# Gates of an encoder layer by Strassen's seven products over pairs of channel tiles, and the stages before them put in another order

**Profiler page.** One profiled execution on the slowest core, in us unless ns is written; L12 is line 12 of the kernel. 1 busy time (PEld: TensorE's weight loads), 2 busy tenths in 40 slices (PEclk: granted clock), 3 DMA queues, 4 the chain that ended last, 5 costly groups with the idle time before them and its releaser, 6 DMA issues.

```text
span 2450.3 us, 36044 instructions; the slowest of 8 cores (2438.0 to 2450.3 us)
## 1 busy us (share of the span) xinstructions
PE 2330.0 (95%) x14460; PEld 1189.7 (49%) x14460; DVE 833.0 (34%) x1368; ACT 974.2 (40%) x1165; POOL 51.9 (2%) x101
## 2 busy tenths in 40 slices
PE   5999998999999978799999999999989989999998
PEld 2444445777777633344444444444434434444443
DVE  2666573111100153522222221573244225323521
ACT  3666548999999835211111111222014003201400
POOL 1000000000000000000000000000000000000000
PEclk8999998999999989899999999999999999999999
DMA  9999605000010321355444456344534435343444
GB/s 187 176 186 184 117 5 119 28 27 27 18 24 14 70 35 35 56 90 84 81 69 69 82 109 153 69 69 70 86 70 86 72 66 103 70 77 73 91 103 137
DMA packets 27570, 201.53 MB, mean 82 GB/s; under 512 B 2960, under 2 KB 3216, under 8 KB 15120
## 3 DMA queue, kind: packets, MB, share of 16 engines
q0 software_dynamic: 13968, 153.26, 36.7%
q1 hardware_dynamic: 13440, 45.97, 5.9%
HBM read 344.09 MB, written 8.39 MB: 144 GB/s over the span
## 4 chain that ended last, share of the span: by engine, by line
PE 70%; ACT 19%; DVE 4%; DMA 3%; issue 3%; POOL 0%; DVEq 0%; ACTq 0%; POOLq 0%
PE psum L303 54%; ACT arena L810 18%; PE psum L752 15%; DVE arena L1110 2%; DMA arena<-wup 2%; DMA arena<-xT_all 1%; PE psum L329 1%; PE psum L306 1%; ACT L810 1%; PE psum L445 0%; DVE arena L1343 0%; DVE arena L1531 0%; DVE arena L1354 0%; DVE arena L1423 0%; DVE arena L1536 0%
## 5 line engine op out<-in xcount | busy, mean ns | idle before, releaser
L303 PE MATMUL psum<-arena 128*128 128x512 bf16 (+2 forms) x7844 | 1748.9, 377 | 90.6 <-DVE arena L1110 29.2
L303 PEld LDWEIGHTS psum<-arena 128*128 128x128 bf16 (+1 forms) x7844 | 745.1, 100 | 918.6 <-issue 142.2
L810 ACT ACTIVATE arena<-psum 128x1536 bf16<-128x1536 f32 (+4 forms) x568 | 600.3, 1181 | 1015.4 <-PE psum L752 515.6
L1110 DVE TENSOR_TENSOR arena<-arena,psum 128x512 f32<-128x512 f32 x392 | 269.1, 687 | 904.5 <-PE psum L303 730.7
L752 PE MATMUL psum<-arena 128*128 128x512 bf16 x1680 | 363.4, 379 | 5.4 <-DVE arena L1110 5.4
L810 ACT ACTIVATE arena<-arena 128x512 bf16<-128x512 f32 (+5 forms) x360 | 271.9, 766 | 242.6 <-DVE arena L1110 149.9
L1110 DVE TENSOR_TENSOR arena<-arena 128x512 f32<-128x512 f32 (+8 forms) x548 | 339.6, 659 | 59.3 <-DMA arena<-wup 24.2
L445 PEld LDWEIGHTS psum<-arena 128*128 128x128 bf16 x4096 | 260.5, 97 | 82.2 <-issue 1.9
L445 PE MATMUL psum<-arena 128*128 128x129 bf16 x4096 | 289.4, 219 | 0.3 <-ACT arena L810 0.3
L752 PEld LDWEIGHTS psum<-arena 128*128 128x128 bf16 x1680 | 164.2, 98 | 204.1 <-issue 6.3
L1282 DVE COPY arena<-psum 128x129 f32<-128x129 f32 x16 | 4.7, 292 | 393.3 <-PE psum L445 393.3
(11 more groups left out here) (45 smaller groups left out, 186.3 us busy)
## 6 DMA issues: line engine op xcount, KB each, us to landing
arena<-wp POOLq DMA_DIRECT2D x16, 2048.0 KB, 15.9
arena<-wup POOLq DMA_DIRECT2D x16, 2048.0 KB, 15.1
arena<-wdn POOLq DMA_DIRECT2D x16, 2048.0 KB, 15.3
arena<-xT_all POOLq DMA_DIRECT2D x30, 1024.0 KB, 13.0
arena<-wq SPq DMA_DIRECT2D x16, 512.0 KB, 14.2
arena<-xT_own SPq DMA_DIRECT2D x16, 512.0 KB, 3.5
arena<-wout POOLq DMA_DIRECT2D x4, 2048.0 KB, 17.8
arena<-xT_own SPq DMA_DIRECT2D x8, 1024.0 KB, 16.2
```

Source lines behind the costliest of these rows:

```text
L303: return pe.matmul(out, lhsT=lhsT, rhs=rhs, start=start, stop=stop)
L810: return act.activation(out=out, in_=in_, func=func, **kw)
L1110: return dve.tensor_tensor(out=out, in0=in0, in1=in1, op=op)
```

**Old kernel.**

| quantity | value |
|---|---|
| time, median of 3 | 2451.75 us |
| profiled execution | 2452.11 us |
| its span, slowest of 8 cores | 2450.3 us (2438.0 to 2450.3) |
| PE busy | 2330.0 us, 95% of the span |
| DVE busy | 833.0 us, 34% |
| ACT busy | 974.2 us, 40% |
| granted TensorE clock of the slowest core | 0.981 of full speed |

**Reference program.**

```python
h = rms_norm(x, norm_mix)
q, k, v, zg, qm, gate_logits = jnp.split(h @ w_in, SPLIT_IDX, axis=-1)   # gate_logits: 3 x 2048
q = apply_axial_rope(rms_norm(q, q_norm), cos, sin)
k = apply_axial_rope(rms_norm(k, k_norm), cos, sin)
y_attn = self_attention(q, k, v) @ w_attn_o          # 1024 -> 2048
y_gmlp = chunked_gmlp(gelu(zg), sgu_norm, w_spatial, b_spatial) @ w_gmlp_o   # 512 -> 2048
mem_n = rms_norm(mem, mem_norm)                      # 256 memory tokens
y_mem = memory_attention(qm, mem_n, w_mem_kv, mq_norm, mk_norm) @ w_mem_o    # 512 -> 2048
g_a, g_g, g_m = jnp.split(sigmoid(gate_logits), 3, axis=-1)
x = x + (g_a * y_attn + g_g * y_gmlp + g_m * y_mem) @ w_out
x = x + square(relu(rms_norm(x, norm_ffn) @ w_ffn_up)) @ w_ffn_down
```

**Change tried.** For channel tiles 2 to 15 the gates are computed two channel tiles and both token halves at a time. A gate's 2 x 2 block product (two halves of K by two channel tiles, two halves of K by two token halves) takes seven products of 8 matmuls in place of eight. For this VectorE forms three sums and two differences of the weight blocks of each pair, three sums and two differences of hT once, and combines three of the products into the blocks C11 and C22; C21 and C12 add up in PSUM alone. The branch projections of the four tiles follow each gate pair, and VectorE multiplies the four tiles after that. The weights are laid out so that a pair of channel tiles fills two ring buffers: the first two gates in one, the third gate and all branches in the other. There are 21 such pairs. Channel tiles 0 and 1 stay plain, and the first gates now stand between v's tiles.

Beside it, the memory's norm is computed under the attention from a copy of `mem` with the tokens on the partitions; the roots of the memory query, memory key and v norms become powers on GpSimd; the memory projections move up between u's tiles; the first scores are issued ahead of the seventh query tile's transposes; the very first products go by quarters of K across both token groups; in the MLP the squares of the plain tiles go to ScalarE and the sums are put in another order; the output is stored by channel tile instead of by four.

The core of the diff:

```diff
+    NGP = 21
+    TILES = [(1, 0), (0, 1), (0, 0), (1, 1)]
+    GPB = [(4, 5, 3), (0, 1, 2)]
+    g_sum = [B(188, [8, 512], BF16), B(196, [8, 512], BF16), B(4, [8, 512], BF16)]
+    ga_sum = [B(68 + 2 * i, [8, 128], BF16) for i in range(3)]
+    g_u = B(74, [512], F32)
+    gsp = [[B(44 + 8 * i + 2 * k, [512], F32) for k in range(4)] for i in range(2)]
+    accp = [B(60 + 2 * k, [512], F32) for k in range(4)]
+
+    def gate_blocks(P, br):
+
+        wv = ring_of(2 * P + br // 2).rearrange("p a (b c) -> p (a b) c", c=128)
+        o = 32 * (br % 2)
+        return wv[:, o:o + 8], wv[:, o + 8:o + 16], wv[:, o + 16:o + 24], wv[:, o + 24:o + 32]
+
+    def quarters(ap):
+        return ap[:, 0:8, 0:512], ap[:, 0:8, 512:1024], ap[:, 8:16, 0:512], ap[:, 8:16, 512:1024]
+
+    GB = lambda n: n % 2 if n >= 2 else 2 + n
...
-        def mem_stat():
-            w.wait_ge(sg("msq"), 4)
-            w.wait_ge(sg("at_cp"), 8)
-            for c in range(16):
-                i = mm(psum[:, 512 * 5:512 * 5 + 256], ones, msq[:, c], c == 0, c == 15)
-            i.then_inc(sg("mem_stat"), 1)
...
+        mem_proj(0, 0)
         p3_tr(6)
-        mem_stat()
         zu(4)
+        mem_proj(1, 0)
         p3_tr(7)
         zu(5)
-        mem_proj(0, 0)
+        k_mem_tr(0)
+        mem_proj(0, 1)
         zu(6)
-        mem_proj(1, 0)
+        k_mem_tr(1)
+        mem_proj(1, 1)
         zu(7)
...
+        zv_mm(3)
+        m_out(0)
+        zv_mm(4)
+        m_tr(0)
+        m_out(1)
+        zv_mm(5)
+        m_tr(1)
+        m_out(2)
         gate(0, 0)
+        zv_mm(6)
+        m_tr(2)
+        m_out(3)
+        zv_mm(7)
+        m_tr(3)
+        gate(0, 1)
+        zv_mix(0)
+        zv_mix(1)
+        m_out(4)
+        branch(0, 0)
+        gate(0, 2)
+        m_tr(4)
+        m_out(5)
         zv_mix(2)
         zv_mix(3)
-        m_out(4)
-        branch(0, 0)
-        gate(0, 1)
-        m_tr(4)
-        m_out(5)
-        gate(0, 2)
+        gate(1, 0)
+        branch(0, 1)
         m_tr(5)
         m_out(6)
         zv_mix(4)
         zv_mix(5)
-        branch(0, 1)
+        gate(1, 1)
         branch(0, 2)
-        gate(1, 0)
         m_tr(6)
         m_out(7)
         zv_mix(6)
         zv_mix(7)
         branch(1, 0)
-        gate(1, 1)
+        gate(1, 2)
         m_tr(7)
-        gate(1, 2)
         branch(1, 1)
         branch(1, 2)
-        for it in range(2, 32):
-            gate(it, 0)
-            branch(it, 0)
-            gate(it, 1)
-            branch(it, 1)
-            gate(it, 2)
-            branch(it, 2)
+        def gate_pair(P, br):
+            p = 3 * (P - 1) + br
+            a11, a12, a21, a22 = gate_blocks(P, br)
+            x11, x12, x21, x22 = quarters(hT)
+            bc_, bb, ba = GPB[p % 2]
+
+            def product(at, a, b, first):
+                for k in range(8):
+                    m = pe.matmul(bank(at), lhsT=a[:, k], rhs=b[:, k], start=first and k == 0, stop=k == 7,
+                                  skip_group_check=True)
+                m.then_inc(sg("pr"), 1)
+
+            w.wait_ge(ring_sem(2 * P + br // 2), ring_val(2 * P + br // 2))
+            w.wait_ge(sg("a_sum"), 5 * p + 3)
+            w.wait_ge(sg("b_sum"), 8)
+            if p == 0:
+                w.wait_ge(sg("m_on"), 8)
+                w.wait_ge(sg("mo_cp"), 8)
+                w.wait_ge(sg("gated"), 12)
+            if p == 1:
+                w.wait_ge(sg("sig"), 12)
+            w.wait_ge(sg("c22"), p - 1)
+            w.wait_ge(sg("sig"), 12 + 4 * (p - 2) + 2 if p >= 2 else 0)
+            product(bc_, ga_sum[0], g_sum[0], True)
+            product(bb, ga_sum[1], x11, True)
+            product(ba, ga_sum[2], x22, True)
+            w.wait_ge(sg("b_dif"), 8)
+            w.wait_ge(sg("f_t"), p + 1)
+            product(bb, a22, x21, False)
+            w.wait_ge(sg("b_dif"), 16)
+            w.wait_ge(sg("f_u"), p + 1)
+            product(ba, a11, x12, False)
+            w.wait_ge(sg("a_sum"), 5 * p + 5)
+            w.wait_ge(sg("sig"), 12 + 4 * p + 1)
+            w.wait_ge(sg("b_sum"), 24)
+            product(bb, a12, g_sum[1], False)
+            w.wait_ge(sg("sig"), 12 + 4 * p + 2)
+            product(ba, a21, g_sum[2], False)
+
+        def branch_pair(P, br):
+            p = 3 * (P - 1) + br
+            src, nk, base = ysrc[br]
+            wv = ring_of(2 * P + 1).rearrange("p a (b c) -> p (a b) c", c=128)
+            w.wait_ge(ring_sem(2 * P + 1), ring_val(2 * P + 1))
+            w.wait_ge(sg("mix_ps"), 8)
+            for i, (ci, t) in enumerate(TILES):
+                n = 12 + 4 * p + i
+                w.wait_ge(sg("gated"), n - 1 if n >= 14 else 0)
+                for k in range(nk):
+                    m = mm(bank(6 + n % 2), wv[:, 32 + 16 * ci + base - 48 + k], src[:, k, t * 512:(t + 1) * 512], k == 0, k == nk - 1)
+                m.then_inc(sg("br_mm"), 1)
+
+        for it in range(2, 4):
+            for br in range(3):
+                gate(it, br)
+                branch(it, br)
+        for P in range(1, 8):
+            for br in range(3):
+                gate_pair(P, br)
+                branch_pair(P, br)
...
+        for p in range(NGP):
+            bc_, bb, ba = GPB[p % 2]
+            g = gsp[p % 2]
+            w.wait_ge(sg("merged"), 4)
+            w.wait_ge(sg("gated"), 12 + 4 * (p - 1) if p >= 2 else 0)
+            w.wait_ge(sg("pr"), 7 * p + 4)
+            ev(g[0], bank(bb), AF.Sigmoid).then_inc(sg("sig"), 1)
+            w.wait_ge(sg("pr"), 7 * p + 5)
+            ev(g[1], bank(ba), AF.Sigmoid).then_inc(sg("sig"), 1)
+            w.wait_ge(sg("c11"), p + 1)
+            ev(g[2], g[2], AF.Sigmoid).then_inc(sg("sig"), 1)
+            w.wait_ge(sg("c22"), p + 1)
+            ev(g[3], g[3], AF.Sigmoid).then_inc(sg("sig"), 1)
...
+        def mem_squares(mt):
+            w.wait_ge(sg("d_mem"), 16 * (mt + 1))
+            own()
+            tt_(memN_sq, memN, memN, ALU.mult).then_inc(sg("mem_sq"), 1)
+            w.wait_ge(sg("mem_sq"), mt + 1)
+            dve.reduce_sum(out=mem_ss[:, mt:mt + 1], in_=memN_sq, axis=AX.X).then_inc(step.up(), 1)
+
+        def mem_root():
+
+            own()
+            dve.tensor_scalar(out=mem_ms, in0=mem_ss, scalar1=1.0 / D, scalar2=None, op0=ALU.mult).then_inc(sg("mem_ms"), 1)
+
+        def mem_gain(half):
+            w.wait_ge(sg("d_mem"), 16 * (half + 3))
+            for c in range(8):
+                dve.tensor_scalar(out=memn[:, 8 * half + c], in0=memT[:, c], scalar1=g_mem[8 * half + c], scalar2=None,
+                                  op0=ALU.mult).then_inc(sg("memn"), 1)
...
+        x11, x12, x21, x22 = quarters(hT)
+
+        def g_add(q):
+
+            for k in range(8):
+                u, v = ((x11, x22), (x21, x22), (x11, x12))[q]
+                tt_(g_sum[q][:, k], u[:, k], v[:, k], ALU.add).then_inc(sg("b_sum"), 1)
+
+        def g_sub(q):
+
+            for k in range(8):
+                u, v = ((x21, x11), (x12, x22))[q]
+                tt_(u[:, k], u[:, k], v[:, k], ALU.subtract).then_inc(sg("b_dif"), 1)
+
+        def ga_new(p):
+
+            P, br = p // 3 + 1, p % 3
+            a11, a12, a21, a22 = gate_blocks(P, br)
+            w.wait_ge(ring_sem(2 * P + br // 2), ring_val(2 * P + br // 2))
+            w.wait_ge(sg("pr"), 7 * (p - 1) + 3 if p else 0)
+            tt_(ga_sum[0], a11, a22, ALU.add).then_inc(sg("a_sum"), 1)
+            tt_(ga_sum[1], a21, a22, ALU.add).then_inc(sg("a_sum"), 1)
+            tt_(ga_sum[2], a11, a12, ALU.add).then_inc(sg("a_sum"), 1)
+
+        def ga_dif(p):
+
+            a11, a12, a21, a22 = gate_blocks(p // 3 + 1, p % 3)
+            w.wait_ge(sg("a_sum"), 5 * p + 3)
+            tt_(a12, a12, a22, ALU.subtract).then_inc(sg("a_sum"), 1)
+            tt_(a21, a21, a11, ALU.subtract).then_inc(sg("a_sum"), 1)
+
+        def gate_1(p):
+            bc_, bb, ba = GPB[p % 2]
+            w.wait_ge(sg("pr"), 7 * p + 1)
+            w.wait_ge(sg("c22"), p)
+            dve.tensor_copy(out=g_u, in_=bank(bc_)).then_inc(step.up(), 1)
+            own()
+            w.wait_ge(sg("pr"), 7 * p + 2)
+            tt_(g_u, g_u, bank(bb), ALU.subtract).then_inc(sg("f_t"), 1)
+            if p == 0:
+                g_sub(1)
+            w.wait_ge(sg("f_t"), p + 1)
+            w.wait_ge(sg("pr"), 7 * p + 3)
+            tt_(g_u, g_u, bank(ba), ALU.subtract).then_inc(sg("f_u"), 1)
+
+        def gate_2(p):
+            bc_, bb, ba = GPB[p % 2]
+            w.wait_ge(sg("f_u"), p + 1)
+            w.wait_ge(sg("gated"), 12 + 4 * (p - 1) if p >= 2 else 12)
+            w.wait_ge(sg("merged"), 4)
+            w.wait_ge(sg("pr"), 7 * p + 6)
+            tt_(gsp[p % 2][2], g_u, bank(bb), ALU.add).then_inc(sg("c11"), 1)
+            w.wait_ge(sg("pr"), 7 * p + 7)
+            tt_(gsp[p % 2][3], g_u, bank(ba), ALU.add).then_inc(sg("c22"), 1)
+
+        def gated_pair(p):
+            P, br = p // 3 + 1, p % 3
+            own()
+            for i, (ci, t) in enumerate(TILES):
```

(192 more changed lines are left out.)

221 lines of the change are left out of this document (97 added, 124 removed).

**Forecast.** TensorE was taken to set the pace where the change acts, with VectorE in the way: 2451.75 - 36.6 + 31 + 6 - 30 - 5, about 2417 us, between 2378 and 2448.

**After the run.** The edit saved 3.3% of the run time.

The kernel after took 2368.81 us (median of 4, 2368.34 to 2369.24) against 2451.42 us before: a ratio of 0.9665, 95% interval 0.9646 to 0.9684, 82.6 us less.

What follows compares the result with a forecast made beforehand.

Steps and rivals of the forecast that it cites:

- The gates themselves: In the gate stage: matmuls left out set against waits for VectorE and around the first pair, gaining about nothing.
- 36.6 us of matmuls left out: In the gate stage: seven products for eight take away 168 of 1,344 gate matmuls at 0.218 us, 36.6 us.
- 31 us of branch tiles waiting for VectorE: In second and third branch pairs: third and fourth tile wait for multiplications, 2.2 us in 14 of 21 pairs, 31 us.
- 6 us around the first pair: Around the first gate pair: 16 differences of hT, 0.41 us each, hold up the last plain tile and first pair.
- I count 30 us of these as gone: Waits at the memory norm, roots, v's tiles and first scores: 30 us counted as taken away.
- the square roots moved off ScalarE: The roots leave ScalarE, one of the waits taken away: 15.2 us stood behind ScalarE, within the 30 us counted.
- the 29.2 us behind VectorE: TensorE's waits behind VectorE: shares of 29.2 us go as gates fill v's gaps and first scores start earlier.
- The stores: At the output: storing it by channel tile was claimed to save 5 us.
- The strongest way to the other side: All 21 pairs stall 4 us on VectorE, 84 us; removed waits return for half: near 2485 us; slower by over 2%: 0.05.

**Why the prediction was wrong.**

The main cause of the outcome is waits of TensorE at three places outside the gates, which the change took away together with the lower clock that followed them. With these three alone put back the kernel took 2426.6 us, 57.8 us more than the 2368.8 of after, out of the 82.6 us gained. Put back singly they cost 24.8 us (VectorE stood at weight sums whose weights had not landed, in the MLP's down projections), 23.1 us (the memory's norm and its projections behind the attention) and 11.0 us (the gates behind v's tiles).

**The gates themselves: right in mechanism, some 7 us too dear.** The prediction set 36.6 us of matmuls left out against 31 us of branch tiles waiting for VectorE and 6 us around the first pair, nothing in sum. The gate stage went from 416.5 to 409.8 us, and with plain gates put back in the new kernel the time rose by 6.5 us, to 2375.3. The stalls were there where the prediction had them, in the pairs of the second and third branch, at 1.7 us in 13 of the 14 and not 2.2, since VectorE's first multiplication ended 2.6 us behind the seventh product and not 3.2, and its second 4.0 us and not 4.8. The last pair lost 0.9 us. That is 23 us in all; of the 36.3 us saved (168 x 0.216) some 5.4 went around the first pair (a wait of 2.83 us, and 21.6 us for a pair of 19.0), near the 6 predicted, which leaves 7.9 us, near the 6.7 measured. The reason named, two weight differences ahead of the multiplications that free the banks, was shown too: with the differences moved off that place a pair takes 16.38 us for 17.25, and the kernel 2355.3.

**"I count 30 us of these as gone": this step failed.** It summed the waits outside the gates: the memory's norm, the square roots moved off ScalarE, v's tiles and the first scores. Outside the gate stage and the stores 83.5 - 6.7 - 4.2 = 72.6 us went. The stretches with the waits that it named gave 42.8 of them (24.6, 13.9 and 4.3), and the MLP, which it put at nothing without a reason, gave 29.8 (4.7 and 25.1). The page before had the sign of the MLP's part in its row of VectorE's operations, whose last field is the engine's idle time ahead of them and what ended most of it:

```profile
L1110 DVE TENSOR_TENSOR arena<-arena 128x512 f32<-128x512 f32 (+8 forms) x548 | 339.6, 659 | 59.3 <-DMA arena<-wup 24.2
```

- The MLP was left out of the sum. The prediction took the 29.2 us behind VectorE as belonging to v's tiles and the start of attention, but 6.15 + 6.16 + 5.76 = 18.1 us of them were three gaps in the down projections, and only 9.1 us stood in v's stretch. The row above says that VectorE stood 24.2 us behind the DMA that brings the up projection's weights, and 8.2 us of them stood in the very row from which the prediction took the price of a weight difference. And the diff had the cure, though not in the part of it shown: one condition that forms the weight sums later. It was read as a change of order and not set beside that row. With that condition alone put back the gaps are 6.5 to 6.9 us again and the kernel takes 2393.6 us.
- Waits were counted at their length alone. Behind the long ones matmuls ran slower: after the three gaps of the down projections 64 matmuls took 16.50, 16.00 and 15.94 us where they take 13.8 at full clock, 7.0 us more in sum, and that makes the 25.1 us of that stretch with the 18.1 us of waits. Behind the memory's norm two waits of 17.3 us stood in a stretch that got 24.6 us shorter: the clock there had been 0.90 on the mean and became 1.00 (the 16 matmuls of the norm went too, by an estimate under 2 us at half the columns of those that take 0.216). The Trainium skill, page "TensorE: Matmul & The Clock Gate", part 1, says that the array has two states, 1.2 GHz when it has been idle and 2.4 GHz when it has been busy; the trace agrees, with a granted clock of 0.50 in the 4 us that followed a wait of 9.9 us. The waits of 1.02 us in the gate pairs had no such tail: the next 56 matmuls took 12.25 us, as in pairs without a wait.

The square roots moved off ScalarE, which the prediction counted among these waits, brought little by themselves: of the 15.2 us behind ScalarE 6.8 stayed, and 7.42 us had been the wait for the squares of the memory's norm; with that norm put back and the roots left on GpSimd it was 6.45 us again.

**The stores: near.** 5 us were set for the output stored by channel tile; the end behind the last matmul went from 7.5 to 3.3 us, 4.2 us by the traces; no run put the old stores back.

**The strongest way to the other side** was a stall of 4 us in all 21 pairs and half of the waits back elsewhere. The stalls were 1.7 us in 13 pairs, the first branch had none, and the longest wait behind VectorE that was left in the kernel was 5.7 us, ahead of attention, where it had stood before as well (6.3 us).

The 24.8 us outside the three places were taken apart by a run only for the gates (6.5 us). By the traces the gates have 6.7 of them, the start and the attention 4.3, the plain tiles and first pairs of the MLP 4.7, the stores 4.2; the remaining 5 us or so lie between attention and gates.

**What to carry to other kernels.**

VectorE stood 8.22 us at the first operation whose input had not come, and the additions behind it, whose input was there, stood too; so work ahead for the next stage belongs where its DMA has landed, not where the engine first has time. When long waits of TensorE are counted as gone, count also the slow matmuls that follow each. And when a saving on TensorE hands work to VectorE, look at which of VectorE's operations free the banks and put what isn't urgent behind those: here that place was worth 13.5 us, twice what seven products for eight had brought.

**What was not expected of the hardware.**

The three gaps on TensorE, 18.1 us, cost 25.1 us, over a third more than their length. What the matmuls behind a gap lost did not grow with it: on the eight cores of the kernel before the gaps were 3.1 to 6.4 us long, and the 64 matmuls behind each took 1.5 to 2.9 us over 13.8, the 2.9 behind a gap of 4.70 us and only 1.5 behind one of 6.39. The Trainium skill, page "DVE: scalar operands, raw-bit mode, write accounting and state across instructions", section 5, says that VectorE's queue is one in-order queue; the trace agrees: while the sums waited 8.22 us, the additions behind them, whose input had been complete, waited too. And the waits at three places, in two parts of the kernel, added up to within 1.1 us (57.8 measured together, 58.9 singly), so each could be priced on its own.
